# Splitting each partition's row of the f32 weight source into two pieces with gaps

### What does this kernel compute?

```python
h = rmsnorm(x, g_pre1);  z = h @ w_in               # 512 S5 | 256 pool | 256 queries
y_ssm  = glu(gelu(s5_scan(z[..., :512])))           # 32 groups x 64 complex states
y_pool = multiscale_pool(z[..., 512:768]) ; y_mem = memory_attention(z[..., 768:])
gates  = sigmoid(h @ w_gate + b_gate)               # three gates of 1024
merged = sum(gates[b] * (branch[b] @ w_br[b]))
x = x + rmsnorm(merged @ w_out, g_post1)
h2 = rmsnorm(x, g_pre2)
a, g = split(h2 @ w_ffn_up)                         # 2 x 2816
x = x + rmsnorm((gelu(causal_conv3(a)) * g) @ w_ffn_down, g_post2)
```

### What does the change do?

`wsrc` was 4096 f32 per partition and unit, all in a row. Now each partition has two pieces of 2048 f32, each followed by 32 unused f32, and a unit of fewer than 4096 columns is spread evenly over the two pieces. The cast of a unit reads two pieces per partition and writes them to the same places of `wbf` as before. The loads of `in0` and `kv` read the two pieces likewise. The loads from `wbf` are as they were. In the words that come with the change, the casts then move in packets of 4 KB instead of 32 KB.

```diff
+PIECE = 2048
+GAP = 32
+NPC = UCAP // PIECE
@@ def unit_host(u, W):
-    out = np.zeros((128, UCAP), np.float32)
-    out[:P, :KC * nc_] = a
+    out = np.zeros((128, NPC, PIECE + GAP), np.float32)
+    out[:, :, :KC * nc_ // NPC] = a.reshape(128, NPC, KC * nc_ // NPC)
@@ def build(M):
-    wsrc = din("wsrc", [NU, 128, UCAP])
+    wsrc = din("wsrc", [NU, 128, NPC, PIECE + GAP])
@@ def cast_weights(count):
-                po_.dma_start(out=wbf[ui, :, 0:tot], in_=wsrc[ui, :, 0:tot]).then_inc(s_cv[ui], 16)
+                po_.dma_start(out=wbf[ui, :, 0:tot].rearrange("p (a b) -> p a b", a=NPC),
+                              in_=wsrc[ui, :, :, 0:tot // NPC]).then_inc(s_cv[ui], 16)
@@ def pool_prog(po_):
-                po_.dma_start(out=wkv, in_=wsrc[UIDX["kv"]]).then_inc(s_wkv, 16)
+                po_.dma_start(out=wkv.rearrange("p (a b) -> p a b", a=NPC), in_=wsrc[UIDX["kv"], :, :, 0:PIECE]).then_inc(s_wkv, 16)
@@ def sp_prog(sp):
-        sp.dma_start(out=winf.rearrange("p a b -> p (a b)"), in_=wsrc[UIDX["in0"]]).then_inc(s_win, 16)
+        sp.dma_start(out=winf.rearrange("p (c a) b -> p c (a b)", c=NPC), in_=wsrc[UIDX["in0"], :, :, 0:PIECE]).then_inc(s_win, 16)
```

### What does the profiler show before the change?

One profiled execution on the slowest core, in us unless ns is written; L12 is line 12 of the kernel. 1 busy time (PEld: TensorE's weight loads), 2 busy tenths in 40 slices (PEclk: granted clock), 3 DMA queues, 4 the chain that ended last, 5 costly groups with the idle time before them and its releaser, 6 DMA issues.

```text
span 1536.9 us, 29308 instructions; the slowest of 8 cores (1523.5 to 1536.9 us)
## 1 busy us (share of the span) xinstructions
PE 1238.6 (81%) x10368; PEld 955.8 (62%) x10368; DVE 749.5 (49%) x1573; ACT 627.2 (41%) x1333; POOL 360.2 (23%) x426
## 2 busy tenths in 40 slices
PE   3989974719487878999968998899588989959993
PEld 1566642517375667767846786588367767837782
DVE  6766873481225444462364537534554363345513
ACT  4544422222244345333534443245366533344531
POOL 0779420230224000032340000343200003430003
PEclk9999977758788899998979999899699998979997
DMA  9948939458973699244323333343132343313331
GB/s 194 137 72 114 136 64 193 111 82 114 168 186 110 113 184 186 95 151 181 125 83 107 131 97 130 125 177 117 54 112 104 103 149 130 124 56 110 129 131 62
DMA packets 33151, 190.13 MB, mean 124 GB/s; under 512 B 9040, under 2 KB 9936, under 8 KB 18640
## 3 DMA queue, kind: packets, MB, share of 16 engines
q1 hardware_dynamic: 25856, 143.68, 28.1%
q0 software_dynamic: 7152, 44.57, 21.0%
HBM read 223.56 MB, written 39.65 MB: 171 GB/s over the span
## 4 chain that ended last, share of the span: by engine, by line
PE 56%; DVE 13%; issue 10%; DMA 6%; POOL 6%; ACT 6%; another core or an unknown queue 2%; DVEq 0%; ACTq 0%; POOLq 0%; SPq 0%
PE ps L537 43%; DMA s_wA<-wbf 5%; ACT s_arena L1299 2%; PE ps L571 2%; PE ps L580 2%; PE ps L831 2%; DVE s_arena L1895 2%; POOL s_arena L2065 2%; DVE s_arena L1887 2%; DVE s_arena L1785 2%; PE ps L829 1%; DMA s_arena<-wsrc 1%; PE ps L551 1%; POOL s_arena L1990 1%
## 5 line engine op out<-in xcount | busy, mean ns | idle before, releaser
L537 PE MATMUL ps<-s_arena,s_wA 128*128 128x260 bf16 (+1 forms) x6784 | 851.4, 284 | 161.3 <-DVE s_arena L1887 43.4
L537 PEld LDWEIGHTS ps<-s_arena,s_wA 128*128 128x128 bf16 x6784 | 668.2, 100 | 318.6 <-issue 198.4
L2065 POOL TENSOR_TENSOR s_arena<-s_arena 128x520 f32<-128x520 f32 (+1 forms) x64 | 103.1, 1641 | 655.7 <-DVE s_arena L1819 655.7
L1827 DVE SCALAR_TENSOR_TENSOR s_arena<-s_arena,ps 128x520 f32<-128x520 f32 (+1 forms) x96 | 66.9, 697 | 228.0 <-ACT s_arena L1180 109.6
L1895 DVE SCALAR_TENSOR_TENSOR s_arena<-s_arena,s_prm 128x520 f32<-128x520 f32 (+1 forms) x88 | 67.2, 764 | 192.2 <-ACT s_ahist L1304 192.2
L1180 ACT ACTIVATE s_arena<-ps,s_hbias 128x520 f32<-128x520 f32 (+1 forms) x96 | 66.6, 696 | 180.3 <-PE ps L537 180.2
L1819 DVE SCALAR_TENSOR_TENSOR s_arena<-s_arena,s_prm,s_rstd 128x520 f32<-128x520 f32 (+1 forms) x64 | 81.5, 1321 | 99.2 <-ACT s_rstd L1052 98.8
L1287 ACT COPY s_arena<-s_ahist 128x2 f32<-128x2 f32 x132 | 21.1, 191 | 222.7 <-PE ps L537 221.3
L1029 ACT ACTIVATE s_sq<-s_arena 128x520 bf16<-128x520 f32 (+1 forms) x128 | 78.8, 634 | 65.4 <-DMA s_arena<-xT 38.0
L1299 ACT ACTIVATE s_arena<-ps,s_prm 128x520 f32<-128x520 f32 (+1 forms) x132 | 81.2, 658 | 0.0
L1331 ACT COPY s_arena<-ps 128x520 f32<-128x520 f32 (+1 forms) x32 | 19.0, 594 | 129.6 <-PE ps L537 129.6
(11 more groups left out here) (230 smaller groups left out, 1530.4 us busy)
## 6 DMA issues: line engine op xcount, KB each, us to landing
s_wA<-wbf SPq DMA_DIRECT2D x84, 1024.0 KB, 4.9
s_wA<-wbf SPq DMA_DIRECT2D x32, 704.0 KB, 4.1
wbf<-wsrc POOLq DMA_DIRECT2D x21, 1024.0 KB, 18.1
s_wA<-xpre POOLq DMA_DIRECT2D x12, 1024.0 KB, 11.6
s_wB<-wbf SPq DMA_DIRECT2D x20, 512.0 KB, 7.1
s_arena<-xT SPq DMA_DIRECT2D x3, 2080.0 KB, 19.8
yT<-s_arena SPq DMA_DIRECT2D x3, 2080.0 KB, 7.5
wbf<-wsrc POOLq DMA_DIRECT2D x8, 704.0 KB, 18.5
```

The lines of the kernel that those rows point to most:

```text
L537: ins = pe.matmul(ap[:, hf, 0:hn], lh, rh[:, hf * hn:(hf + 1) * hn], start=kc == 0, stop=kc == kcn - 1)
L1827: v.scalar_tensor_tensor(out=halves(dst, t), in0=halves(tA[:, ot % 4, :], t), scalar=1.0, in1=ap[:, :, 0:hn], op0=ALU.add, op1=ALU.mult).t ...
L2065: po_.tensor_tensor(out=x[:, ot, 0:n], in0=x[:, ot, 0:n], in1=tf[:, u % 3, 0:n], op=ALU.add).then_inc(s_x2, 1)
```

### What were the times without the change?

| | |
|---|---|
| time, median of 3 runs | 1545.48 us (lowest 1545.0) |
| profiled execution, its own time | 1538.48 us |
| its span, slowest core | 1536.9 us |
| PE busy | 1238.6 us (81%) |
| DVE / ACT / POOL busy | 749.5 / 627.2 / 360.2 us |
| granted TensorE clock, slowest core | 0.898 |
| DMA | 33151 packets, 190.13 MB, mean 124 GB/s |

### What happened to the run time?

The kernel now needs 1.5% less time.

The change makes the kernel 1.5% faster: the ratio to before is 0.9851, with a 95% interval of 0.9827 to 0.9876, and by the bound of 2% that is "within 2%". The three runs that count took 1519.68, 1521.94 and 1524.2 us, against a median of 1545.24 us before. (Some runs of both kernels were disturbed by a lower clock on one die; they are left out of the ratio, though the plain median over four runs, 1544.38 us, includes two of them.) The profiled execution took 1519.68 us, its slowest core, core 2, 1518.1 us.

The account below looks back on a forecast made before the run. TensorE was taken to bound the kernel, with gains only in the first 600 us. Terms of 15, 5, 3 and 5 made 28 us, 22 kept after some came back: 1545.5 - 22 = 1523 us, range 1500 to 1546.

Parts of the forecast that it names:

- The cause named: First 600 us: loads taking turns with 32 KB cast packets on the DMA engines are held up; 4 KB packets shorten turns.
- The 25.1 us stall shrinks by about 15: First 600 us: TensorE's 25.1 us standstill for one 512 KB load into s_wB shrinks by about 15 us.
- A load's eight turns cost 9 us instead of 28.6: 512 KB s_wB loads beside casts: an estimated 1.1 us per 4 KB turn, eight turns about 9 us instead of 28.6.
- The 14.7 us stall gives 5: TensorE's 14.7 us standstill for the first s_wA load, in a stretch also full of plain bytes, gives 5 us.
- The small waits for s_wA give 3: First 600 us: TensorE's 8.6 us of standstill in seven small pieces gives about 3 us.
- ScalarE's 38 us of waits for x give 5: ScalarE's waits for xT, 38.0 us, give perhaps 5 us on the path.
- Six us come back, as the casts are dearer: Of 28 us gained, 22 kept: 1 MB casts may take 20 to 26 us, GpSimd's queue has eight times the descriptors.
- The way to the other side: 1 MB casts landing in 26 us delay up-projection loads at several units: about 1580 us; slower by over 2%: chance 0.05.

### Why was the prediction right, and where its steps failed?

The forecast was 1523 us in a range of 1500 to 1546; the measured times are 1520 to 1524 us. The cause named was the main one: **a DMA engine serves the two queues one packet at a time, in turn, so the length of the casts' packets sets how long the weight loads beside them take.** In the merge of the first tile, 190 cast packets and 192 load packets went through in 40 us, the loads with 14.7% of the time; with the change it was 285 and 285 in 20 us, the loads with 59.8% (53.6% where their packets had 8 KB, as before). That shortened the first merge by 14.6 us (TensorE's wait for one weight load fell from 25.1 to 9.8 us) and the first up projection by 12.2 us. The Trainium skill states this rule (DMA: Bandwidth & Descriptors, section Queues, rings and completion order): each engine goes round the queue rows that have work and leaves a row only at the end of a packet. With that rule the trace's counts agree. The run in which the source's addresses were shifted but the packets stayed long had a ratio of 1.0004, so it is the length that acts and not the place in HBM.

Point by point:

- **"The 25.1 us stall shrinks by about 15."** It shrank to 9.8 us. Right in size, and confirmed alone: with only the full units split it was 10.2 us, with only the short ones split 25.5.
- **"A load's eight turns cost 9 us instead of 28.6."** Wrong. I took the median landing of the 512 KB loads for that of the one that TensorE waits for. That one took 50.3 us on core 7, because it stood in its own queue behind a 1 MB weight load (42.4 us to landing) and a 2 MB x load (49.2), and it still takes 34.7. The median went only from 28.6 to 23.8. The 9 us per long packet was also too much: 4.13 MB of casts in 40 us at 87.6% of 16 engines is, by estimate, 4.4 us for a 32 KB packet. The two errors met in a stall of the right size.
- **"The 14.7 us stall gives 5."** It gave 2.4: 12.3 us remain.
- **"The small waits for s_wA give 3."** This is the term that was mis-sized. The forecast reckoned only with the long packets of the 1 MB casts, but the change also halves those of the 704 KB casts, from 5.6 to 2.8 KB. Those casts fill the first up projection, which became 12.2 us shorter. With only the short units split it was 11.0 us shorter (106.2 to 95.2), and TensorE's waits for these loads fell from 8.6 us to 0.7. The stretch gains more than these waits add up to. On core 7 the same matmuls also took 84.0 us instead of 86.5, at a mean granted clock of 0.98 instead of 0.96. The forecast had no term for that.
- **"ScalarE's 38 us of waits for x give 5."** The waits fell to 10.3 us, but no gain can be assigned to them. The first, for the first tile's x, fell from 16.7 to 10.4 us on core 7, and yet the first S5 copy came at 299.1 us instead of 299.0. The second, in the merge, is a wait for the next tile's input. With one piece per partition it fell from 21.3 to 7.3 us, and the whole merge got only 4.8 us shorter.
- **"Six us come back, as the casts are dearer."** The casts are later (1 MB: 18.1 to 22.4 us; 704 KB: 18.5 to 35.4 us), yet TensorE was not found waiting for one: SyncE's queue waited 1.0 us in all for casts on core 2 and 2.1 on core 7. GpSimd's queue as a whole got 1.9 times its packets (7152 to 13648), not eight times. What came back, 4.0 us of prefix and 2.3 us later on, the forecast had not named. A likely source of the prefix's part is that in0's own f32 load was split as well: it takes 26.5 us instead of about 18. With that load and the kv cast unsplit, the median core took 1504.8 us instead of 1509.2. It stays likely and not shown, as the prefix was 302.4 us in a run that reads in0 unsplit. Where the 2.3 us come from is open.
- **The way to the other side** (a cast 8 us late stalls the up projection, 1580 us) did not happen, though the 704 KB casts landed 17 us later. Even with four pieces, where they take 37.8 us, SyncE's queue waited only 6.2 us for casts on the slowest core, and the kernel got faster: ratio 0.973.

So the cause was right, and the sum of 22 us came out in part by luck. Its parts were 15 (found 14.6 in the merge), 3 (found 12.2 in the up projection), 10 for two waits (at most a few) and 6 given back (found 6.3, for another reason): a term that was 9 us too small met one that was some 8 us too large.

### What carries over to other kernels?

When bulk traffic with slack (casts made ahead of time) shares the DMA engines with loads that somebody waits for, make the bulk's packets short and leave the urgent ones long. The bulk lands later and costs nothing while it has slack. Here 4 KB gave 1.5% and 2 KB 2.7%, or 22.5 and 35.2 us on the median core; with 8 KB it was under 2 us. Treat each transfer by its own urgency: do not split an urgent load for uniformity's sake (here that seems to have cost 4 us), and size the gain by the one load that ends the stall, with all that stands before it in its queue, not by a median.

### What did the runs show of the hardware?

- Rows that are contiguous on both sides of a copy in HBM were joined across partitions. The page's software queue had 7152 packets with joined rows and 9168 with 64 unused f32 between them: 2016 more, which is 96 more for each of the 21 full casts (128 packets instead of 32). A gap per four partitions left it at 7152.
- The two queues' packets went one for one in stretches in which both had transfers moving: 190 and 192 with casts of 32 KB, 285 and 285 with 4 KB, 424 and 425 with 2 KB (records of under 512 bytes are counted too). Longer windows can show less of the loads, because their queue pauses. With the change, core 7 had 78 and 76 at 360 to 365 us but 132 and none at 370 to 375. With four pieces, 410 to 440 us had 1028 to 504, and inside it 120 and 122 (410 to 415) beside 233 and 25 (425 to 430). SyncE's queue waited 30.5 of the 35 us from 405 to 440 for TensorE to free a buffer, so pauses are the likelier reason; no run isolates it.
- Shorter packets cost the DMA engines little in total. The software queue's share of the 16 engines' span was 21.0% with 7152 packets, 21.1% with 13648, and 22.4% with 22608. Executions scatter by as much: the run with in0 and kv unsplit, 13520 packets, had 22.6%.
